# Summing the squares of three RMS norms in float on VectorE before the statistics matmul, in a two-layer decoder step on eight cores

### What is the reference?

```python
def rms_norm(x, g):
    xf = x.astype(jnp.float32)
    y = xf * lax.rsqrt(jnp.mean(xf * xf, axis=-1, keepdims=True) + RMS_EPS)
    return (y * g.astype(jnp.float32)).astype(x.dtype)
...
    h = rms_norm(x, g_pre1) * (1 + sc1) + sh1
    proj = jnp.einsum('bld,de->ble', h, w_in)
    ...
    mixed = jnp.einsum('bld,de->ble', g_conv * y_conv + g_attn * y_attn, w_o)
    x = x + ga1 * rms_norm(mixed, g_post1)
    h2 = rms_norm(x, g_pre2) * (1 + sc2) + sh2
    ff = jnp.einsum('blf,fd->bld', jnp.square(jax.nn.relu(jnp.einsum('bld,df->blf', h2, w_ff1))), w_ff2)
    x = x + ga2 * rms_norm(ff, g_post2)
```

### What does the change do?

Squares of pre1, pre2 and post1 are written in float (four pairs of chunks, in other parts of `big`). VectorE adds the four pairs in three operations of 128x768, the last of them written as bf16, and two matmuls instead of eight make the mean. The new steps `sum` get their places in the tables; the last squares of a pre norm move behind the block of the last gate, and some pre statistics and normalised chunks move one block later. The norm post2 keeps its 8 matmuls.

```diff
     for c in range(0, NCH, 2):
-        out.append((at["res"][c + 1], ("res", which, t, l, c)))
+        out.append((at["res"][c // 2], ("res", which, t, l, c)))
...
     if nxt:
-        out.append((at["res"][7], ("sq", pre) + nxt + (6,)))
+        out.append((at["sq"], ("sq", pre) + nxt + (6,)))
+        out += [(at["sum"][i], ("sum", pre) + nxt + (i,)) for i in range(3)]
         out.append((at["pre"], ("rms", pre) + nxt))
...
-AT_WO = {"rms": 1, "res": (3, 3, 5, 5, 7, 7, 9, 9), "pre": 14, "nrm": (15, 15, 16, 16, 17, 17, 18, 18)}
-AT_FF1 = {"rms": 1, "res": (3, 3, 4, 4, 6, 6, 8, 8), "pre": 12, "nrm": (12, 12, 13, 13, 15, 15, 17, 17)}
-AT_FF2 = {"rms": 1, "res": (1, 1, 3, 3, 5, 5, 7, 7), "pre": 11, "nrm": (11, 11, 11, 11, 13, 13, 13, 13)}
-AT_GATE = {"rms": 1, "res": (3, 3, 5, 5, 6, 6, 8, 8), "pre": 12, "nrm": (12, 12, 13, 13, 15, 15, 16, 16)}
+AT_WO = {"rms": 1, "res": (3, 5, 7, 9), "sq": 11, "sum": (12, 12, 13), "pre": 15, "nrm": (16, 16, 17, 18)}
+AT_FF1 = {"rms": 1, "res": (3, 4, 6, 8), "sq": 9, "sum": (7, 9, 10), "pre": 13, "nrm": (13, 14, 15, 17)}
+AT_FF2 = {"rms": 1, "res": (1, 3, 5, 7), "sq": 7, "sum": (5, 7, 9), "pre": 11, "nrm": (11, 11, 13, 13)}
+AT_GATE = {"rms": 1, "res": (3, 5, 6, 8), "sq": 9, "sum": (7, 9, 10), "pre": 13, "nrm": (13, 13, 15, 16)}
...
-                    wo.append((12 + m, [("dense", t, l, "wo", m)] + ([("stat", "post1", t, l, m - 2)])))
-                wo[-1][1].append(("stat", "post1", t, l, 6))
+                    wo.append((12 + m, [("dense", t, l, "wo", m)]))
+                    if m in (4, 6, 7):
+                        wo[-1][1].append(("sum", "post1", t, l, (m - 3) // 2))
...
+            if which != "post2":
+                claim(b)
+                pe.wait_ge(v_norm, "sum", which, t, l, 2)
+                for i in range(2):
+                    ins = mm(bank(b)[:, lo:T], ones_m[:], square_sums(which, t)[:, i, lo:T], i == 0, i == 1)
+                ps_full.done(ins, ("stats", which, t, l))
+                emptied[b] = (a_norm, ("ln", which, t, l))
+                return
...
+        def summed(which, t, l, i):
+
+            lo = lo_of(which, t, l)
+            acc = squares(which, t, 0)
+            out = square_sums(which, t) if i == 2 else acc
+            dve.wait_ge(a_sq, which, t, l, 2 * i + 3)
+            if i:
+                dve.wait_ge(v_norm, "sum", which, t, l, i - 1)
+            v_norm.done(tt(out[:, :, lo:T], acc[:, :, lo:T], squares(which, t, i + 1)[:, :, lo:T], ALU.add), ("sum", which, t, l, i))
```

More of the change, by code:

```diff
@@ L163, in norm_chain @@
     for c in range(0, NCH, 2):
-        out.append((at["res"][c + 1], ("res", which, t, l, c)))
+        out.append((at["res"][c // 2], ("res", which, t, l, c)))
         if nxt and c > 0:
-            out.append((at["res"][c + 1], ("sq", pre) + nxt + (c - 2,)))
+            out.append((at["res"][c // 2], ("sq", pre) + nxt + (c - 2,)))
     if nxt:
-        out.append((at["res"][7], ("sq", pre) + nxt + (6,)))
+        out.append((at["sq"], ("sq", pre) + nxt + (6,)))
+        out += [(at["sum"][i], ("sum", pre) + nxt + (i,)) for i in range(3)]
         out.append((at["pre"], ("rms", pre) + nxt))
         for c in range(0, NCH, 2):
-            out.append((at["nrm"][c], ("nrm", pre) + nxt + (c,)))
-    return out
-AT_WO = {"rms": 1, "res": (3, 3, 5, 5, 7, 7, 9, 9), "pre": 14, "nrm": (15, 15, 16, 16, 17, 17, 18, 18)}
-AT_FF1 = {"rms": 1, "res": (3, 3, 4, 4, 6, 6, 8, 8), "pre": 12, "nrm": (12, 12, 13, 13, 15, 15, 17, 17)}
-AT_FF2 = {"rms": 1, "res": (1, 1, 3, 3, 5, 5, 7, 7), "pre": 11, "nrm": (11, 11, 11, 11, 13, 13, 13, 13)}
-AT_GATE = {"rms": 1, "res": (3, 3, 5, 5, 6, 6, 8, 8), "pre": 12, "nrm": (12, 12, 13, 13, 15, 15, 16, 16)}
+            out.append((at["nrm"][c // 2], ("nrm", pre) + nxt + (c,)))
+    return sorted(out, key=lambda o: o[0])
+AT_WO = {"rms": 1, "res": (3, 5, 7, 9), "sq": 11, "sum": (12, 12, 13), "pre": 15, "nrm": (16, 16, 17, 18)}
+AT_FF1 = {"rms": 1, "res": (3, 4, 6, 8), "sq": 9, "sum": (7, 9, 10), "pre": 13, "nrm": (13, 14, 15, 17)}
+AT_FF2 = {"rms": 1, "res": (1, 3, 5, 7), "sq": 7, "sum": (5, 7, 9), "pre": 11, "nrm": (11, 11, 13, 13)}
+AT_GATE = {"rms": 1, "res": (3, 5, 6, 8), "sq": 9, "sum": (7, 9, 10), "pre": 13, "nrm": (13, 13, 15, 16)}
 def woven(units, extras):
@@ L255, in make_plan @@
 def make_plan():
-    plan = [("sq", "pre1", 0, 0, c) for c in range(0, NCH, 2)] + [("rms", "pre1", 0, 0)]
+    plan = [("sq", "pre1", 0, 0, c) for c in range(0, NCH, 2)] + [("sum", "pre1", 0, 0, i) for i in range(3)] + [("rms", "pre1", 0, 0)]
     plan += [("mod", 0, "sc1"), ("mod", 0, "sh1")]
     plan += [("nrm", "pre1", 0, 0, c) for c in range(0, NCH, 2)]
-    first_b = [(9 + c // 2, ("sq", "pre1", 1, 0, c)) for c in range(0, NCH, 2)] + [(13, ("rms", "pre1", 1, 0))]
+    first_b = [(9 + c // 2, ("sq", "pre1", 1, 0, c)) for c in range(0, NCH, 2)] + [(13, ("sum", "pre1", 1, 0, i)) for i in range(3)] + [(13, ("rms", "pre1", 1, 0))]
     first_b += [(14 + c // 2, ("nrm", "pre1", 1, 0, c)) for c in range(0, NCH, 2)]
-    first_b.insert(6, (15, ("h_norm",)))
+    first_b.insert(9, (15, ("h_norm",)))
     cgxc = [(kind, m) for m in range(NCH) for kind in ("cg", "xc")]
@@ L318, in make_plan @@
     b = NTILE - 1
-    end = {"rms": 0, "res": (0,) * 8}
+    end = {"rms": 0, "res": (0,) * 4}
     return plan + [s for _, s in norm_chain(b, DEPTH - 1, "post2", end)]
@@ L520, in square_of, with squares, square_sums @@
         s = TL[t].side
[L521 to L526, removed]
-        return sqr[s][:, m % 2, :]
+        return sqr[s][:, m % 2, :]
+    def squares(which, t, p):
+        room = 4 + 2 * p if which == "post1" else (0, 2, 12, 14)[p]
+        return big[TL[t].side].rearrange("p c t -> p (c t)").bitcast(F32).rearrange("p (c t) -> p c t", c=16)[:, room:room + 2, :]
+    def square_sums(which, t):
+        room = 24 if which == "post1" else 4
+        return big[TL[t].side][:, room:room + 2, :]
     AFFINE = {"pre1": (0, 1), "pre2": (3, 4)}
@@ L837, in tensor_program @@
             elif s[0] == "rms" and s[1] in ("pre1", "pre2"):
-                for m in range(NCH):
-                    stat(*s[1:], m)
+                stat(*s[1:], 7)
             elif s[0] == "conv":
@@ L866, in square @@
             wait_x(act, which, t, l, c + 1)
-            first = 24 if which == "pre2" else 0
-            a_sq.done(e.activation(out=big[TL[t].side][:, first + c:first + c + 2, lo:T], in_=x_of(which, t, l)[:, c:c + 2, lo:T], func=AF.Square),
+            a_sq.done(e.activation(out=squares(which, t, c // 2)[:, :, lo:T], in_=x_of(which, t, l)[:, c:c + 2, lo:T], func=AF.Square),
                       (which, t, l, c), (which, t, l, c + 1))
@@ L887, in scaled @@
             act.wait_ge(v_set, "der", l, part)
-            a_sq.done(e.activation(out=square_of(which, t, m)[:, lo:T], in_=pv[:, lo:T], func=AF.Square), (which, t, l, m))
+            room = square_of(which, t, m) if which == "post2" else squares(which, t, m // 2)[:, m % 2, :]
+            a_sq.done(e.activation(out=room[:, lo:T], in_=pv[:, lo:T], func=AF.Square), (which, t, l, m))
             a_evac.done(e.activation(out=mixed[g.side][:, m, lo:g.Tp], in_=pv[:, lo:g.Tp], func=AF.Identity, scale=der[:, l, kg, m, 0:1]), (kind, t, l, m))
@@ L1256, in vector_program @@
                 values(*s[1:])
+            elif s[0] == "sum":
+                summed(*s[1:])
             elif s[0] == "res":
```

### What does the profiler show before the change?

How to read it: one execution, slowest core, us unless ns; L and a number is a source line. 1 busy time by engine, 2 the same in 40 slices (tenths; PEclk the granted TensorE clock), 3 DMA queues, 4 the chain that set the end, 5 groups by cost and what they waited for, 6 DMA issues and landing times.

```text
span 2468.7 us, 44755 instructions; the slowest of 8 cores (2462.5 to 2468.7 us)
## 1 busy us (share of the span) xinstructions
PE 2392.6 (97%) x16704; PEld 1444.1 (58%) x16704; DVE 1019.6 (41%) x1975; ACT 1002.2 (41%) x1811; POOL 247.0 (10%) x470
## 2 busy tenths in 40 slices
PE   5899999999999999999999999999999999999997
PEld 4555566665667655556665556665565666555564
DVE  1256441335551436551145654043647215464512
ACT  2543442344452444453245353244435324444421
POOL 1111111111111010011010000100000101000000
PEclk9999999999999999999999999999999999999999
DMA  9775789986768854467555465775455755635561
GB/s 190 123 125 91 122 136 151 156 142 112 131 111 137 204 95 77 81 120 119 100 92 104 80 116 102 120 183 103 82 90 83 120 100 90 111 66 93 83 109 59
DMA packets 75646, 278.41 MB, mean 113 GB/s; under 512 B 8688, under 2 KB 9840, under 8 KB 75376
## 3 DMA queue, kind: packets, MB, share of 16 engines
q0 software_dynamic: 67104, 244.35, 60.4%
q1 hardware_dynamic: 8336, 31.21, 3.8%
HBM read 509.60 MB, written 14.17 MB: 212 GB/s over the span
## 4 chain that ended last, share of the span: by engine, by line
PE 88%; DVE 4%; issue 3%; ACT 2%; DMA 2%; DVEq 0%; POOL 0%; ACTq 0%; POOLq 0%
PE pall L555 88%; DMA wslot<-w_in 2%; DVE att L1003 1%; DVE hu L1003 1%; DVE big L1003 1%; DVE hu L1037 1%; DVE xT L1003 0%; ACT L877 0%; ACT big L919 0%; ACT L919 0%; ACT att L935 0%; ACT big L861 0%; ACT att L940 0%; ACT rstd L877 0%; DVEq L96 0%
## 5 line engine op out<-in xcount | busy, mean ns | idle before, releaser
L555 PE MATMUL pall<-hu,wslot 128*128 128x384 bf16 (+2 forms) x7776 | 1282.5, 323 | 15.4 <-DMA wslot<-w_in 12.5
L555 PEld LDWEIGHTS pall<-hu,wslot 128*128 128x128 bf16 x7776 | 752.6, 98 | 498.4 <-issue 47.8
L555 PE MATMUL pall<-big,wslot 128*128 128x384 bf16 (+3 forms) x5512 | 897.4, 318 | 16.9 <-DVE big L1003 14.1
L555 PEld LDWEIGHTS pall<-big,wslot 128*128 128x128 bf16 x5512 | 526.0, 98 | 347.3 <-issue 29.4
L1003 DVE TENSOR_TENSOR big<-big 128x384 bf16<-128x384 bf16 (+2 forms) x481 | 166.8, 354 | 325.7 <-ACT big L921 314.1
L921 ACT ACTIVATE big<-pall 128x384 bf16<-128x384 f32 (+1 forms) x384 | 177.9, 483 | 244.1 <-PE pall L555 242.0
L1003 DVE TENSOR_TENSOR att<-att,Etab 128x1024 bf16<-128x1024 f32 (+1 forms) x144 | 171.4, 1193 | 183.2 <-ACT att L935 183.1
L1003 DVE TENSOR_TENSOR big<-pall,big 128x384 bf16<-128x384 f32 (+1 forms) x288 | 151.8, 543 | 159.7 <-PE pall L555 125.0
L888 ACT ACTIVATE sqr<-pall 128x384 bf16<-128x384 f32 (+1 forms) x96 | 46.4, 483 | 378.3 <-PE pall L555 378.3
L1003 DVE TENSOR_TENSOR hu<-hu,rstd 128x768 f32<-128x768 f32 (+1 forms) x96 | 89.4, 931 | 237.5 <-ACT rstd L879 237.5
L1296 POOL DMA_DIRECT2D wslot<-w_ff x192 | 101.6, 530 | 846.8 <-PE pall L555 846.5
(11 more groups left out here) (90 smaller groups left out, 1074.6 us busy)
## 6 DMA issues: line engine op xcount, KB each, us to landing
wslot<-w_ff POOLq DMA_DIRECT2D x192, 512.0 KB, 10.0
wslot<-w_in POOLq DMA_DIRECT2D x150, 512.0 KB, 10.7
wslot<-w_ada POOLq DMA_DIRECT2D x48, 512.0 KB, 11.7
wslot<-w_brc POOLq DMA_DIRECT2D x24, 512.0 KB, 7.2
wslot<-w_bra POOLq DMA_DIRECT2D x24, 512.0 KB, 6.7
wslot<-w_o POOLq DMA_DIRECT2D x24, 512.0 KB, 6.4
xT<-xin SPq DMA_DIRECT2D x12, 768.0 KB, 12.3
yout<-xT SPq DMA_DIRECT2D x24, 384.0 KB, 9.9
```

What stands on the lines that cost most here:

```text
L555: return pe.e.matmul(out, lhsT=lhsT, rhs=rhs, start=start, stop=stop, **kw)
```

### What were the times without the change?

| what | before |
|---|---|
| time, median of 3 runs | 2470.52 us |
| time of the profiled execution | 2470.36 us |
| its span on the slowest core | 2468.7 us |
| TensorE matmul busy | 2392.6 us (97%) |
| VectorE busy | 1019.6 us (41%) |
| ScalarE busy | 1002.2 us (41%) |
| share of TensorE in the chain that ended last | 88% |
| TensorE waiting for VectorE's writes of big (line 1003) | 20.1 us in 17 waits |
| TensorE waiting for weights of w_in | 12.5 us in 8 waits |

### Faster or slower?

The kernel now needs 0.69% more time.

The changed kernel took 2488.75 us in its profiled execution, against 2470.36 us before. The ratio over the undisturbed executions is 1.0069 (95% interval 1.0049 to 1.0089): some 17 us slower.

A forecast was written before the change was run, and what follows sets the result against it. The prediction took TensorE, busy 97% of the span, as the bound. It summed -24 + 12 + 3 to about 9 us faster: 2461 us, range 2443 to 2472.

The forecast's parts named there:

- a stall of about 4.5 us would come at the post1 statistics: Half a head block into TensorE's order, post1 statistics wait about 4.5 us for a sum behind the other tile's last norm pair.
- the stretch around the merge gate would lose 12 us over six passes: Merge gate to MLP's first block: net loss some 1.6 us in ordinary tiles, about 3.5 with sample tile; 12 us altogether.
- the last squares behind the last gate would bring the merge 1.4 us sooner: At the merge gate, moving the last squares ends the last merge about 1.4 us sooner, out of a 1.86 us wait.
- the norm chain at the sample tile's gate block would cost some 3 us in two passes: At the sample tile's gate block, the norm chain comes one block later, costing some 3 us in two passes.
- The 144 matmuls elsewhere give 24 us.: Of 216 matmuls saved, the 144 outside the merge-gate stretch give 24 us, at about 0.165 us each.
- most of the sums as hidden: VectorE's 108 new sums, 0.95 us each, are mostly hidden, since VectorE is busy only 41%.
- it would end slower if the sums held up TensorE by over 8 us at each boundary: At six boundaries, sums holding up TensorE over 8 us each would give about 2480 us; slower by over 2%: chance 0.02.

### Why was the prediction wrong?

The forecast was 2461 us, some 9 us faster; the changed kernel took 2488.75 us, some 17 us slower by the ratio of 1.0069 (1.0049 to 1.0089) and 18.5 us by the spans of the two profiles. The main cause of the loss: the changed kernel makes TensorE wait for a sum of post1's squares that VectorE reaches only after the other tile's norm pairs (the two operations that normalise a pair of chunks). The wait is 4.35 us in an ordinary pass (one layer of a group without the sample rows), and the matmuls behind it run at a lower clock. With post1 alone put back on eight matmuls the kernel took 2469.2 us, 0.9993 of the time before (0.9983 to 1.0002).

That wait was foreseen. The step that failed is the gain that was to pay for it: 24 us from the matmuls saved elsewhere.

- *That a stall of about 4.5 us would come at the post1 statistics.* Right: 4.35 us in both layers of the second group, 2.1 and 3.9 us in those of the first; in the third it was split into a wait for a bank and one of 1.2 us. With the statistics half a block later in the order, and all sums kept, the time fell to 1.0020 of before (1.0007 to 1.0032). So about two thirds of the loss came from TensorE standing idle ahead of those two matmuls with other work queued behind them, the lower clock behind that idle time included.
- *That the stretch around the merge gate would lose 12 us over six passes.* About right: from the post1 statistics of one tile to those of the other the six passes took 199.9 us in place of 184.5, a loss of 15.4. The first pass gained 0.2 us, the other ordinary ones lost 1.6 to 2.3 us (1.6 foreseen), the two with the sample tile 5.1 and 4.7 us (3.5 foreseen): there TensorE also waited 3.8 and 3.6 us for a bank that a VectorE operation of 0.28 us frees, queued behind a sum and norm pairs. The forecast's own terms don't quite add up: 4.5 us less 12 matmuls of 0.165 us and less 1.4 us is 1.1, not 1.6, and four passes at 1.6 with two at 3.5 are 13.4, not 12. Nor is 0.165 us the mean of the plain matmuls by the row that it was read from, which gives 1207.8 / 7136 = 0.169; in a run without waits they follow each other 0.163 us apart. None of this changes the outcome.
- *That the last squares behind the last gate would bring the merge 1.4 us sooner.* Right: the wait of 1.86 us became 0.34, in the five passes that had one. Done alone on the kernel before, this gave 0.9976 (0.9964 to 0.9987).
- *That the norm chain at the sample tile's gate block would cost some 3 us in two passes.* About right: TensorE waited 1.4 and 1.5 us there, where it had waited 0.3 and 0.2.
- *"The 144 matmuls elsewhere give 24 us."* This step failed, and it is 24 of the 27.5 us between forecast and measurement. Outside the stretch above the changed kernel is 18.5 - 15.4 = 3.1 us slower, by the spans, where -24 + 3 = -21 was forecast. The same shows without post1's sums: with the sums of the pre norms and the moved squares alone the kernel has 144 matmuls fewer than before, 23.8 us at 0.165 us each, and took 0.9993 of its time. Six matmuls do give their 0.98 us where no wait follows: around the second group the parts between the other statistics are 0.9 to 1.0 us shorter, once the block of 1.30 us that now stands ahead of some of them is allowed for. Elsewhere the gain was spent, in two ways that can be told apart.
  - First, on the clock: the granted clock was 0.84 in the 10 us behind the 4.35 us wait and 1.00 there before, and 96 matmuls took 17.44 us. With the waits filled by matmuls that serve nothing they took 15.76 us; from the post1 to the pre2 statistics of tile b the six passes took 6.0 us less, and the ratio fell from 1.0069 to 1.0043 (1.0027 to 1.0059; the intervals overlap). The forecast had no term for this.
  - Second, on new waits for sums and for norms one block later: 0.5 to 3.8 us at the pre2 statistics of tile b, 7.0 us in six passes where 1.9 stood before; 2.4 us at one pre1 statistics (0.3 before); 1.3 us at a later block of the sample group in each layer (0.3 before). The forecast counted most of the sums as hidden because VectorE was busy only 41% of the span.
  - These two come to some 15 us of the 24. The rest isn't assigned; part of it stands at the start, where the first statistics wait 5.5 us for a sum in place of 1.6 us for squares, and in the first group.
- *That it would end slower if the sums held up TensorE by over 8 us at each boundary.* The wrong condition: it became slower with 4.35 us at an ordinary one, because the gain elsewhere that was to pay for it did not come.

The sums of the pre norms by themselves: with them and the moved squares, but post1 as before, TensorE's busy time was 2374.7 us and its idle time 93.6 us in the profile; with the moved squares alone 2393.5 and 69.3. They take 18.8 us of work from TensorE and put 24.3 us of idle time in its place. Whether that is a small loss or nothing is open: 0.9993 (0.9983 to 1.0002) against 0.9976 (0.9964 to 0.9987). It is also open whether the sums cost this or the later places that the pre statistics and chunks were given with them; no run has one without the other.

The split of the loss is not exact: the clock and the place of the statistics overlap, since the run that moved the statistics also kept the clock up in the ordinary pass. There, from the post1 statistics of tile a to the pre2 statistics of tile b, the changed kernel took 50.9 us, with the waits filled 49.3, and with the statistics later 47.6.

### What carries over to other kernels?

Work taken off the busiest engine pays only where that engine doesn't meet a wait soon after. Where work on another engine takes its place, ask where in that engine's queue the new work stands and what the busiest engine has queued behind its result. VectorE's idle share of 59% said nothing of the few microseconds in which the chain ran through it. Try the parts of a bundled change apart: here one step (the moved squares) was worth 6 us by itself, and the rest cost over 20.

### What did the runs show of the hardware?

- A wait of 4.35 us costs more than itself: behind it TensorE ran for a while at the lower of its two clocks (1.2 GHz against 2.4), so that 96 matmuls of 128x384 took 17.44 us, not 15.76. Behind the wait of 1.86 us at the same place of the kernel before the granted clock stayed at 1.00.
- The length of a wait alone doesn't tell whether the clock falls. In the changed kernel it was 0.50 soon behind a wait of 2.11 us for a sum, with a wait of 0.77 us shortly ahead of it, and stayed up behind one of 2.46 us (32 matmuls in 5.36 us). With the other waits filled, the same 16 matmuls of the sample tile's pass took 2.76 us behind a wait of 3.62 us in one layer and 5.28 us behind one of 3.63 us in the next.
- The Trainium skill, "TensorE: Matmul & The Clock Gate", section "HAM oscillation — how this bites in real kernels", describes a kernel whose TensorE waits for DMA between bursts and starts each next burst throttled. The trace here agrees for the wait of 4.35 us, which is one for VectorE: 0.84 over the 10 us behind it, and 1.00 with the wait filled by matmuls that serve nothing. It doesn't agree for every wait, as the lines above show.
- Not all of the slow clock is lost time. With the waits filled TensorE's busy time was 2390.7 us, of which the 169 matmuls that serve nothing are an estimated 27.5 (0.163 us each); that leaves some 10 us less than the 2373.6 of the changed kernel, but its time was only some 6 us less. One place shows why: in a sample tile's pass 16 matmuls took 2.76 us in place of 4.21, and the statistics behind them came no sooner, since TensorE waited 1.71 us for VectorE there in place of 1.23.
- Fewer matmuls are not as much less busy time: 216 of 0.165 us are 35.6 us, and TensorE's busy time fell by 19.0. The slower clock is an estimated 10 us of the difference, by the line above; the rest isn't explained.
